# Conformer convolution of a two-layer model: from multiply-add chains on VectorE to tap products on three engines with a tree of additions

**Profiler page.** One profiled execution on the slowest core, in us unless ns is written; L12 is line 12 of the kernel. 1 busy time (PEld: TensorE's weight loads), 2 busy tenths in 40 slices (PEclk: granted clock), 3 DMA queues, 4 the chain that ended last, 5 costly groups with the idle time before them and its releaser, 6 DMA issues.

```text
span 755.3 us, 12441 instructions; the slowest of 8 cores (741.3 to 755.3 us)
## 1 busy us (share of the span) xinstructions
PE 691.1 (92%) x4371; PEld 617.6 (82%) x4371; DVE 470.5 (62%) x843; ACT 342.2 (45%) x591; POOL 56.2 (7%) x92
## 2 busy tenths in 40 slices
PE   0599999889999979999998999899989978899996
PEld 0255579778899869999998999899989977788885
DVE  2543999787898787436433543331246984588885
ACT  4545566555566468224202111293020015578772
POOL 0000000111110100010010111110000000022000
PEclk9999999989999989999999999999999997999999
DMA  8993010656645654299999999999967601899981
GB/s 256 330 312 123 29 37 29 184 163 161 158 131 156 185 196 164 73 297 344 328 321 351 314 337 348 336 326 346 338 251 237 210 1 58 296 330 342 348 297 29
DMA packets 34796, 171.28 MB, mean 227 GB/s; under 512 B 3728, under 2 KB 7984, under 8 KB 21168
## 3 DMA queue, kind: packets, MB, share of 16 engines
q1 hardware_dynamic: 21696, 125.66, 50.7%
q0 software_dynamic: 11520, 41.95, 16.9%
q10 hardware_dynamic: 1520, 2.89, 1.5%
HBM read 169.93 MB, written 0.54 MB: 226 GB/s over the span
## 4 chain that ended last, share of the span: by engine, by line
PE 69%; DMA 13%; DVE 8%; issue 7%; ACT 2%; SPq 1%; DVEq 0%; ACTq 0%; POOLq 0%
PE PS L804 9%; DMA ring<-units 7%; PE PS L823 6%; PE PS L836 6%; DMA prod<-ada 5%; PE PS L698 5%; PE PS L767 5%; PE PS L643 4%; PE PS L583 3%; PE PS L584 3%; PE PS L585 3%; PE PS L569 3%; PE PS L715 3%; PE PS L791 3%; DVE wtt L1665 3%
## 5 line engine op out<-in xcount | busy, mean ns | idle before, releaser
L1276 DVE SCALAR_TENSOR_TENSOR adar<-adar,csil 128x1024 f32<-128x1024 f32 x62 | 75.5, 1221 | 38.8 <-DMA adar<-ada 38.4
L584 PE MATMUL PS<-u_low,ring_parts 128*128 128x450 f32 x192 | 70.3, 366 | 0.0
L1430 DVE SCALAR_TENSOR_TENSOR arena<-arena,few_s 128x1152 f32<-128x1152 f32 (+1 forms) x88 | 69.3, 850 | 0.6
L1603 DVE SCALAR_TENSOR_TENSOR sm<-PS,mod,sm 128x158 f32<-128x158 f32 (+1 forms) x32 | 11.2, 364 | 85.6 <-PE PS L804 48.3
L487 POOL DMA_DIRECT2D adar<-ada x62 | 32.9, 531 | 411.3 <-DVE adar L1276 313.6
L804 PE MATMUL PS<-big,ring 128*128 128x158 f32 x384 | 54.1, 303 | 3.5 <-ACT zt L1217 3.5
L804 PEld LDWEIGHTS PS<-big,ring 128*128 128x128 f32 x384 | 53.6, 194 | 3.8 <-issue 3.8
L1697 DVE TENSOR_TENSOR w_lo<-ring,w_hi 128x2048 fp32r<-128x2048 f32 x20 | 45.8, 2292 | 11.7 <-ACT w_hi L1200 11.7
L1185 ACT ACTIVATE wd<-sm 128x158 f32<-128x158 f32 (+1 forms) x32 | 9.3, 319 | 82.3 <-DVE sm L1603 82.2
L1200 ACT ACTIVATE w_hi<-ring 128x2048 fp32r<-128x2048 f32 x20 | 38.4, 1921 | 17.4 <-PE PS L823 6.6
L791 PE MATMUL PS<-xsw,ring 128*128 128x158 f32 x288 | 39.3, 297 | 0.0
(11 more groups left out here) (304 smaller groups left out, 1560.7 us busy)
## 6 DMA issues: line engine op xcount, KB each, us to landing
ring<-units SPq DMA_DIRECT2D x77, 1024.0 KB, 10.1
adar<-ada POOLq DMA_DIRECT2D x62, 512.0 KB, 6.2
big<-units SPq DMA_DIRECT2D x28, 1024.0 KB, 9.7
prod<-ada POOLq DMA_DIRECT2D x18, 512.0 KB, 15.3
big<-xT SPq DMA_DIRECT2D x8, 675.0 KB, 11.9
ring<-units SPq DMA_DIRECT2D x8, 512.0 KB, 5.1
abc<-acsD SPq DMA_DIRECT2D x8, 316.0 KB, 5.3
prod<-wb SPq DMA_DIRECT2D x2, 512.0 KB, 26.0
```

Of the source, the lines that this page charges most:

```text
L584: pe.matmul(PS[:, b, 0:SEG], w_high[:, k, :], low, start=False, stop=False)
L1276: dve.scalar_tensor_tensor(out=w, in0=w, scalar=1.0, in1=csil[:, :], op0=ALU.mult, op1=ALU.mult, accum_out=mod[:, t:t + 1]).then_inc(S["ad ...
L1430: ins = dve.scalar_tensor_tensor(out=dst, in0=src, scalar=w, in1=dst, op0=ALU.mult, op1=ALU.add)
```

**Old kernel.**

| what | value |
|---|---|
| time, median of 3 runs | 759.7 us (758.73 to 760.18) |
| profiled execution, span of its slowest core (core 6) from first to last instruction | 755.3 us |
| spans of the eight cores | 741.3 to 755.3 us |
| busy in that span: TensorE, VectorE, ScalarE, GpSimd | 691.1, 470.5, 342.2, 56.2 us |
| Conformer projection on TensorE (line 876) | 565.7 to 596 us |
| diagonal products of three tiles on TensorE (line 883) | 595.9 to 616.9 us |
| VectorE's last chain ends (line 1678) | 620.3 us |
| second projection begins on TensorE (line 906) | 630.25 us |

**Reference program.**

```python
def conformer_conv(u, w_pw1, b_pw1, w_dw, b_dw, ln_g, ln_b, w_pw2, b_pw2):
    a = u @ w_pw1 + b_pw1
    a = a[..., :CONF_WIDTH] * jax.nn.sigmoid(a[..., CONF_WIDTH:])
    a = dwconv_centred(a, w_dw, b_dw)          # CONF_WIDTH = 1024 channels, 31 taps
    a = jax.nn.silu(layernorm(a, ln_g, ln_b))
    return a @ w_pw2 + b_pw2

def reference(...):
    ...
    for i in range(DEPTH):                     # DEPTH = 2
        ...
        if i % 2 == 0:                         # SSD heads and spatial gating
            ...
            h = h + g1 * lat_mix
        else:
            ...
            h = h + g1 * conformer_conv(modulate(h, norm_mix_g[i], sh1, sc1), *p)
        h = h + g2 * sq_relu_mlp(modulate(h, norm_mlp_g[i], sh2, sc2), mlp_w1[i], mlp_w2[i])
        ...
    return rmsnorm(h, final_norm_g)
```

**Change tried.** Tiles 0 to 5 get a buffer of 31 products each (three buffers, used in turn, in memory that is free in this stage). For each tap, the window of the gated values is multiplied by the tap's weight. VectorE makes the products of tile 0, and taps 15 to 30 of tile 1, 18 to 30 of tile 2 and 18 to 30 of tile 5; ScalarE makes the rest of tiles 1 and 5 and all of tile 3, one tap at a time; GpSimd makes the rest of tile 2 and all of tile 4, in one instruction each. VectorE adds the 31 products in five dependent instructions (15, 8, 4, 2 and 1 rows of 128). Tiles 6 and 7 stay diagonals on TensorE; tile 5's diagonals are no longer built.

```diff
--- before.py
+++ after.py
@@ -210,9 +210,13 @@
 
 
 
-CONV_GROUPS = ((0, 1), (2, 3), (4,))
-DIAG_TILES, DIAG_BANKS = (5, 6, 7), (7, 4, 5)
-GATE_AT = ({2: 2, 8: 3, 15: 4, 23: 5}, {1: 6, 8: 7}, {})
+
+DIAG_TILES, DIAG_BANKS = (6, 7), (7, 4)
+TAPPED = (0, 1, 2, 3, 5, 4)
+ACT_TAPS = {1: 15, 3: CW, 5: 18}
+POOL_TAPS = {2: 18, 4: CW}
+TAPS_IN = {0: 0, 1: 1, 2: 2, 3: 0, 4: 1, 5: 2}
+TAPS_BEFORE = {3: 0, 4: 1, 5: 2}
 
 
 class Steps:
@@ -345,12 +349,11 @@
 
     part = lambda name, shape, where, skip=0, dt=F32R: nc.alloc_sbuf_tensor_at(name, list(shape), dt, offset=start[where] + 4 * skip)
     spare = (start["wd"] - start["xw"]) // (4 * P)
-    in_arena, in_xw, in_btok = part("diag_a", [P, CW, P], "arena", D, F32), part("diag_x", [P, spare, P], "xw", 0, F32), part("diag_b", [P, 2 * CW - spare, P], "btok", 0, F32)
+    in_xw, in_btok = part("diag_x", [P, spare, P], "xw", 0, F32), part("diag_b", [P, 2 * CW - spare, P], "btok", 0, F32)
+    taps = [part("taps0", [P, CW, P], "prod", 0, F32), part("taps1", [P, CW, P], "big", 0, F32), part("taps2", [P, CW, P], "arena", KT * WIN, F32)]
 
     def diag(i, tap):
 
-        if i == 2:
-            return in_arena[:, tap, :]
         n = i * CW + tap
         return in_xw[:, n, :] if n < spare else in_btok[:, n - spare, :]
 
@@ -401,7 +404,7 @@
              "conv_done win_ready tiles_ready turned btok_ready scores_done sm_ready seg_ready w_exp w_ready e_ready xw_ready "
              "u_high u_parted x_high x_parted uwin_ready v_high v_parted st_done st_copied y_done y_ready yz_ready ysq_ready stat_done rs_ready yn_ready v_stats v_rstd v_ready "
              "half_done sg_ready hsq_ready vm_ready vb_ready hid_ready c_ready mean_done w_high w_parted hid_high htok_ready vb_parted otok_ready diag_ready last_done last_ready "
-             "mc_ready csq_ready cn_ready pb_ready o_ready mod_ready").split()
+             "mc_ready tile_by_act tile_by_pool csq_ready cn_ready pb_ready o_ready mod_ready").split()
     S = {n: sem(n) for n in names}
 
     def full_unit(eng, no):
@@ -412,6 +415,14 @@
         n = t - N_ADA0
         i = ADA_BUF[n]
         return adar[:, i, :] if i < ADA_OWN else prod[:, i - ADA_OWN, :], ada_full[i], 16 * ADA_LOADS[n]
+
+    def tap_products(eng, t, t0, t1):
+
+        src = ap[:, t, t0:t0 + P]
+        windows = bass.AP(src.tensor, src.offset, [list(src.ap[0]), [1, t1 - t0], [1, P]])
+        first = PAR["w_dw"] + t0 * KT + t
+        weights_ = par[:, first:first + (t1 - t0 - 1) * KT + 1:KT].unsqueeze(2).to_broadcast([P, t1 - t0, P])
+        return eng.tensor_tensor(taps[TAPS_IN[t]][:, t0:t1, :], windows, weights_, ALU.mult)
 
     N_PAR_LOADS = 1
 
@@ -486,6 +497,12 @@
                 dst, full, _n = ada_tile_of(t)
                 pool.dma_start(dst, ada[n]).then_inc(full, 16)
 
+            for n, t in enumerate(POOL_TAPS):
+                pool.wait_ge(read_by["dve"], READ["pa", t][1])
+                if t in TAPS_BEFORE:
+                    pool.wait_ge(S["c_ready"], TAPPED.index(TAPS_BEFORE[t]) + 1)
+                tap_products(pool, t, 0, POOL_TAPS[t]).then_inc(S["tile_by_pool"], 1)
+
             for q in range(CHUNKS):
                 pool.wait_ge(read_by["act"], READ["part", 2 * q + 1][1])
                 pool.tensor_tensor(htok[:, q % 2, :], htok[:, q % 2, :], htok[:, q % 2, :], ALU.mult).then_inc(S["htok_ready"], 1)
@@ -882,12 +899,12 @@
                 for tap in range(CW):
                     ins = pe.matmul(PS[:, DIAG_BANKS[i], 0:P], diag(i, tap), ap[:, t, tap:tap + P], start=tap == 0, stop=tap == CW - 1)
                 ins.then_inc(S["last_done"], 1)
-            for k in range(KT):
-                if k < DIAG_TILES[0]:
-                    pe.wait_ge(S["c_ready"], k + 1)
+            for n, k in enumerate(TAPPED + DIAG_TILES):
+                if n < len(TAPPED):
+                    pe.wait_ge(S["c_ready"], n + 1)
                 else:
-                    pe.wait_ge(S["last_ready"], k - DIAG_TILES[0] + 1)
-                ins = pe.matmul(PS[:, 6, 0:P], ones, cT[:, k, :], start=k == 0, stop=k == KT - 1)
+                    pe.wait_ge(S["last_ready"], n - len(TAPPED) + 1)
+                ins = pe.matmul(PS[:, 6, 0:P], ones, cT[:, k, :], start=n == 0, stop=n == KT - 1)
             ins.then_inc(S["mean_done"], 1)
             for k in range(KT):
                 pe.wait_ge(S["csq_ready"], k // 4 + 1)
@@ -1235,8 +1252,31 @@
                 read(("pg", t))
                 act.activation(zt[:, t % 2, :], PS[:, BANK["pg", t], 0:WIN], ACT.Sigmoid, bias=col("b_pw1", KT + t)).then_inc(read_by["act"], 1)
 
-            for t in range(KT):
-                sigmoid(t)
+            def taps_by_act(t, t0, t1):
+
+                act.wait_ge(read_by["dve"], READ["pa", t][1])
+                if t in TAPS_BEFORE:
+                    act.wait_ge(S["c_ready"], TAPPED.index(TAPS_BEFORE[t]) + 1)
+                for tap in range(t0, t1):
+                    ins = act.activation(taps[TAPS_IN[t]][:, tap, :], ap[:, t, tap:tap + P], ACT.Identity, scale=col("w_dw", tap * KT + t))
+                if t1 == ACT_TAPS[t]:
+                    ins.then_inc(S["tile_by_act"], 1)
+
+            sigmoid(0)
+            sigmoid(1)
+            taps_by_act(1, 0, 8)
+            sigmoid(2)
+            taps_by_act(1, 8, 15)
+            sigmoid(3)
+            taps_by_act(3, 0, 10)
+            sigmoid(4)
+            taps_by_act(3, 10, 21)
+            sigmoid(5)
+            taps_by_act(3, 21, CW)
+            sigmoid(6)
+            taps_by_act(5, 0, 9)
+            sigmoid(7)
+            taps_by_act(5, 9, 18)
             for i, t in enumerate(DIAG_TILES):
                 act.wait_ge(S["last_done"], i + 1)
                 act.activation(cT[:, t, :], PS[:, DIAG_BANKS[i], 0:P], ACT.Identity, bias=col("b_dw", t)).then_inc(S["last_ready"], 1)
@@ -1646,36 +1686,44 @@
                 dve.scalar_tensor_tensor(out=ap[:, t, :], in0=PS[:, BANK["pa", t], 0:WIN], scalar=col("b_pw1", t), in1=zt[:, t % 2, :],
                                          op0=ALU.add, op1=ALU.mult).then_inc(read_by["dve"], 1)
 
-            for t in CONV_GROUPS[0]:
-                gate_values(t)
-            for tiles, following in zip(CONV_GROUPS, GATE_AT):
-                dve.wait_ge(read_by["dve"], max(READ["pa", t][1] for t in tiles))
-
-                if len(tiles) == 2:
-                    chains = [(cT[:, t, :], t, range(CW)) for t in tiles]
-                else:
-                    chains = [(cT[:, tiles[0], :], tiles[0], range(CW // 2 + 1)), (yo[:, 0, 0:P], tiles[0], range(CW // 2 + 1, CW))]
-                for i in range(len(chains[0][2])):
-                    for dst, t, taps in chains:
-                        if i == len(taps):
-                            continue
-                        w, src = col("w_dw", taps[i] * KT + t), ap[:, t, taps[i]:taps[i] + P]
-                        if i:
-                            steps.settle(but=0 if i == CW - 1 and dst is chains[1][0] else 1)
-                            ins = dve.scalar_tensor_tensor(out=dst, in0=src, scalar=w, in1=dst, op0=ALU.mult, op1=ALU.add)
-                        elif taps[0] == 0:
-                            ins = dve.tensor_scalar(dst, src, w, col("b_dw", t), ALU.mult, ALU.add)
-                        else:
-                            ins = dve.tensor_scalar(dst, src, w, None, ALU.mult)
-                        if len(tiles) == 2 and i == CW - 1:
-                            ins.then_inc(S["c_ready"], 1)
-                        else:
-                            steps.mark(ins)
-                    if i in following:
-                        gate_values(following[i])
-                if len(tiles) == 1:
+            def own_taps(t, t0):
+
+                dve.wait_ge(read_by["dve"], READ["pa", t][1])
+                steps.mark(tap_products(dve, t, t0, CW))
+
+            def add_taps(t):
+
+                if t in ACT_TAPS:
+                    dve.wait_ge(S["tile_by_act"], list(ACT_TAPS).index(t) + 1)
+                if t in POOL_TAPS:
+                    dve.wait_ge(S["tile_by_pool"], list(POOL_TAPS).index(t) + 1)
+                p = taps[TAPS_IN[t]]
+                steps.settle()
+                steps.mark(dve.tensor_tensor(p[:, 0:15, :], p[:, 0:15, :], p[:, 16:31, :], ALU.add))
+                for n in (8, 4, 2):
                     steps.settle()
-                    dve.tensor_tensor(chains[0][0], chains[0][0], chains[1][0], ALU.add).then_inc(S["c_ready"], 1)
+                    steps.mark(dve.tensor_tensor(p[:, 0:n, :], p[:, 0:n, :], p[:, n:2 * n, :], ALU.add))
+                steps.settle()
+                dve.scalar_tensor_tensor(out=cT[:, t, :], in0=p[:, 0, :], scalar=col("b_dw", t), in1=p[:, 1, :], op0=ALU.add, op1=ALU.add).then_inc(S["c_ready"], 1)
+
+            gate_values(0)
+            own_taps(0, 0)
+            gate_values(1)
+            own_taps(1, 15)
+            add_taps(0)
+            gate_values(2)
+            own_taps(2, 18)
+            add_taps(1)
```

(10 more changed lines are left out.)

**Effect.** Run time went up by 1.3%.

The changed kernel takes 770.79 us (median of 4 runs, 768.35 to 772.55) where the kernel before took 759.94 us beside it (4 runs, 758.73 to 763.74): ratio 1.0126, 95% interval 1.0084 to 1.0168. It is slower, by about 10 us (9.6 by the ratio, 10.9 between the medians), and its time lies above the range that was forecast.

The account below looks back on a forecast made before the run. TensorE was to bound the convolution stage: nothing gained at the mean (621.8 against 622.0 us), diagonals losing 2 to 3 us of clock, sums returning 1 to 2, so about 1 us more: 760.8 us, range 755.5 to 766.0.

Parts of the forecast that it names:

- VectorE's costs: 0.16 us plus 1.04 ns an element, trees of 5.5 us: Convolution stage: a two-input VectorE instruction costs 0.16 us plus 1.04 ns per partition element; a tree takes 5.5 us, six 33.
- GpSimd takes 3.3 ns an element and has its tiles ready in time: Convolution stage: GpSimd, at 3.3 ns for each element, finishes its tiles' products in time.
- The sum for VectorE, gate 6 at 605.7 us: Convolution stage: VectorE's trees 33 us, products 10.3, eight gates 6.4 end at 616.5, with waits 617.5; gate 6 about 605.7.
- The path moves to TensorE: projections held up, diagonals late, nothing gained: Convolution stage: late gates delay projections of tiles 6 and 7 about 4 us; diagonals end at 619.7, mean 621.8, no gain.
- The clock costs the diagonals 2 to 3 us, and the following sums give back 1 to 2: TensorE idles some 5 us before the diagonals; clock loss costs them 2 to 3 us, following sums may return 1 to 2.
- The strongest case for faster: the clock holds, 756.5 us: TensorE's clock holds through the diagonals and the sums behind them run at full clock: about 756.5 us; faster given 0.30.

**Why the prediction was wrong.**

The prediction said 760.8 us, about 1 more than before, and the kernel took 770.8, outside the range of 755.5 to 766.0. The cause of the loss is that GpSimd's two products and VectorE's instructions with two inputs in SBUF did not run at the same time; the prediction put this cost at nothing. In the changed kernel an addition of 2.15 us took 5.84 and the masking of a gate 6.18 instead of 0.32, each ending soon after a product of GpSimd (2.01 and 0.18 us), 9.5 us of standstill on the engine whose gates TensorE waits for. With the products left out and the rest kept (ScalarE filled 18 of the missing rows) the kernel took 0.9993 of the time before (0.9968 to 1.0018); with the same two products alone added to the kernel before, into a buffer that nothing reads, the stage from the first to the second projection of the layer grew by 10.7 us and the kernel by a factor of 1.0201 (1.0090 to 1.0313).

Step by step:

- *VectorE's costs: 0.16 us plus 1.04 ns an element, trees of 5.5 us.* Right where GpSimd was silent: 1920 elements took 2.15 us, and a tree (the five additions of a tile) 5.3 us from its first addition (577.57) to the end of its last (582.84).
- *GpSimd takes 3.3 ns an element and has its tiles ready in time.* This is the step that failed: GpSimd entered the sum only by when its tiles are ready, and what its products cost VectorE stood at nothing, where the runs show 9.5 us. In time the tiles were: the trace has no wait of VectorE for them. But the rate was misread, and the misreading hid the cause. The 3.3 ns came from squarings of 512 elements with records of 1.7 us. In the changed kernel 3968 elements took 6.89 us, 1.74 ns each, at which 512 take 0.89 us. The other 0.8 us was GpSimd standing still, by this estimate from the rate, and the trace of the kernel before bears it out, in these timeline lines of the following MLP:

```profile
675.70 2.29 DVE L1697 TENSOR_TENSOR w_lo<-ring,w_hi 128x2048 fp32r<-128x2048 f32 x1 [0.46 <-ACT w_hi L1200]
677.91 0.68 DVE L1702 TENSOR_TENSOR hid_lo<-PS,hid_hi 128x512 fp32r<-128x512 f32 x1
...
677.19 1.71 POOL L491 TENSOR_TENSOR arena<-arena 128x512 f32<-128x512 f32 x1 [4.32 <-ACT arena L1206]
```

  GpSimd's record starts at 677.19, while VectorE subtracts with two inputs in SBUF until 677.99; 677.99 + 0.89 is 678.88, and the record ends at 678.90. All eight squarings lie like this one: each begins while such a subtraction has about 0.8 us left. VectorE's subtraction kept its usual 2.29 us, which looks as if the two engines did not disturb each other. It shows only that the one that is first is not held up, and here GpSimd was never first.
- *The sum for VectorE, gate 6 at 605.7 us.* That is 40.0 us after the first projection. The changed kernel had it at 50.1, and once GpSimd's products were out it came at 40.0 on the slowest core and by 42.2 on the others. The sum was right to some 2 us but for one missing term of 9.5 us (the rest, 0.5 on the slowest cores, is a later start of the first gate).
- *The path moves to TensorE: projections held up, diagonals late, nothing gained.* Right, for a kernel in which GpSimd makes no products: there TensorE waited 3.4 us in the projections (about 4 were forecast) and 5.9 before the diagonals (some 5), and the kernel came out level. With the products the waits were 6.2 and 11.5 us. Without the products and with the gates put ahead of the trees as well, the stage shrank by a further 6.0 us, so it is indeed these waits that eat what the tree and the third diagonal tile save.
- *The clock costs the diagonals 2 to 3 us, and the following sums give back 1 to 2.* Right in size. The 110 products of the longest group took 15.15 us instead of 12.44, behind an idleness of 11.5 us, with the granted clock at 0.50 when they began; behind 5.9 us, without GpSimd's products, they took 13.95 on the slowest core and up to 14.99 on the others, which is 1.5 to 2.6 more than before. The sum of the squares, at full clock this time, took 2.0 us instead of 3.75.
- *The strongest case for faster: the clock holds, 756.5 us.* It did not hold. The terms of this case also add up to less: 0.2 us on the mean and 1 to 2 from the sums give 757.5 to 758.5. And no case for slower by more than 6 us was made, since none had the two engines in each other's way.

The Trainium skill's page GPSIMD Engine Reference, section Specifications, says that GpSimd's SBUF interfaces are shared with VectorE, with contention when VectorE's instruction has two SBUF inputs. The traces agree, and by that rule the forecast would have been slower. The Trainium skill's page Advanced Engine Details and Errata, section Mode Summary, says that GpSimd's instructions and VectorE's in a two-port mode block each other; no run here shows VectorE in such a mode. The size came from the trace: the additions and the maskings were caught for all that was left of a product, while the subtraction of line 1702 above, with one input in PSUM, ran its usual 0.68 us over GpSimd's squaring.

**What to carry to other kernels.**

Work given to GpSimd is not free because GpSimd is idle: if VectorE, with two inputs in SBUF, is on the path and GpSimd's instruction reads two as well, add that instruction's duration to VectorE's chain, and compare it with the duration of the same work on VectorE (here 6272 elements at 1.74 ns, 10.9 us, against 6.7, and VectorE alone was the faster: 1.0048 against 1.0126). Before a rate is taken from a record, look at what ran on the neighbouring engine when it began: a waiting instruction counts as busy. And when long instructions replace short ones on an engine that also feeds another, look first at where the small feeding instructions stand; in the kernel without GpSimd's products, moving five gates and their sigmoids forward shortened the stage by 6.0 us on the slowest cores.

**What the runs showed of the hardware.**

- A GpSimd product and a VectorE instruction, both with two inputs in SBUF, excluded each other for whole instructions, both ways: a multiply-add of 0.34 us lasted 6.97 us behind one product, and GpSimd's squaring, by estimate 0.89 us of work, stood for 0.8 us behind a subtraction. This was seen for additions, products with a broadcast operand and multiply-adds, all in float32. What GpSimd with a single input would do was not tried.
- A VectorE subtraction with one input in PSUM and one in SBUF took 0.68 us beside GpSimd's squaring, no more than in its other records.
- GpSimd's product took 1.74 ns an element and partition when it had not to wait (3968 in 6.89 us), against 1.04 for VectorE: 1.7 times slower, and not the 3.2 times that its waiting records suggested.
